# Attention units reordered behind their slabs: transposes, scores two units ahead, values

## Chip, cores and metric

One NeuronCore of one Trainium2 chip. The metric is the device time of one execution in microseconds (us); it is given as the median of repeated runs.

## What is computed

Two transformer-like blocks in a row, 512 tokens by 1024 channels, all in float32. Cut to the parts that matter here:

```python
# block 1: 8 query heads, 2 key/value heads, window of one block back
h = rmsnorm(x); q, k, v, u, g_attn, g_ssm = split(h @ w_in)
y_attn = sliding_window_attention(q, k, v) @ w_attn_branch     # 128 queries x 256 keys
z = s5_ssm(u) ...; x = x + rmsnorm(merged @ w_out); x = x + rmsnorm(relu(h @ w_ff_in)**2 @ w_ff_out)
# block 2: 16 query heads, 4 key/value heads, one block back and one forth
u, g_lru, q, k, v, z = split(rmsnorm(x) @ w_in)
uc = conv4(u)                                                  # depthwise, along the tokens
y_a = (rg_lru(uc, forward) + rg_lru(uc, backward)) * gelu(g_lru)
y_b = banded_attention(q, k, v)                                # 128 queries x up to 384 keys
x = x + (gates * (y_a, y_b)) @ w_out; x = x + (silu(gate) * up) @ w_ffn_out; rmsnorm(x)
```

In both attentions: probs = exp(scores + bias - max) / (sum + sink), out = probs @ v.

## The kernel before

**Weights as slabs.** All large products are done in three passes of a reduced float32 type: a weight is split into a high and a low part, and so is the activation, and hi*hi, hi*lo and lo*hi are summed in a PSUM bank (L1620 to L1622). Weights come as slabs of eight 128x128 tiles. SyncE loads slab n into `raw`; ScalarE copies it to `w_hi` (`split`, L488); VectorE subtracts to make `w_lo` (`split`, L930); TensorE then runs `gemm` over it: 24 matmuls of 128x512. Both splits run two slabs ahead.

**Engines and queues.** Each of the four engines executes a list written out by hand, strictly in that order, with semaphore waits between the lists. TensorE's work in an attention is `attention` from L1795, ScalarE's is `attention` from L639, VectorE's is `attention` from L1187. There is no planner.

**A unit.** An attention is cut into units of 128 queries by four heads: 8 units in the first attention, 16 in the second. A unit has 1 to 3 chunks of 128 keys: in the first attention 1 for units 0 and 1 and 2 for the rest, in the second 2 for units 0 to 3 and 12 to 15, and 3 for units 4 to 11. A unit u goes through

- scores S(u): four products on TensorE (L1804), one for each head;
- `logits(u)` on VectorE: bias and scores added, head by head (L1198, L1201), the row maximum (L1208), three small steps; it first waits until unit u-2, whose buffer it takes, is transposed (L1193);
- `exponentials(u)` on ScalarE (L651, L654);
- `inverse_sums(u)` and `scaled_probs(u)` on VectorE (L1217 to L1225);
- transposes T(u) on TensorE (L1826), four for each chunk, into PSUM banks 3 and 4 in turn; ScalarE copies each chunk to `pt` (`probs_t`, L673);
- values V(u): products of `pt` with v into bank 5 (L1837), taken out by ScalarE (`take_outputs`, L662 or L664), in the first attention also by VectorE (L1232).

**What lies between the units.** `between(u)` on TensorE is slab number u of another part of the network: the `gate_s` slabs in the first attention; in the second the 16 slabs `u2`, even ones of the convolution's input, odd ones of the gelu's input, and then one slab of the next stage. All of them are summed in bank 0 of `gp`. The counterpart on ScalarE is `gate(u)`: for an even slab of the second attention it takes the bank to `tmp` (L561); for an odd slab it first waits for the convolution of the slab before and makes its high part (`a_hi`, L777 and L778), and then takes the bank through gelu (L561). On VectorE `between(u)` splits a slab (L930) and then, for an even slab, runs the convolution (L1437 to L1442), or, for an odd one, makes its low part (`a_low`, L965).

**The order before.** TensorE, in loop step u: T(u), with S(u+2) behind the second chunk, then the slab u+1, then V(u). So a slab lies between T(u) and V(u). ScalarE, step u: `take_outputs(u-1)`, the first two chunks of `probs_t(u)`, `exponentials(u+1)`, the third chunk, `split`, `gate(u+1)`. VectorE, step u: `logits(u+2)`, `inverse_sums(u+1)`, `scaled_probs(u+1)`, `between(u+1)`; this list is not touched by the change:

```python
                for u in range(n):                 # L1243
                    if A.name and u:
                        outputs_low(u - 1)
                    if u + 2 < n:
                        logits(u + 2)
                    if u + 1 < n:
                        inverse_sums(u + 1)
                        scaled_probs(u + 1)
                        between(u + 1)
```

Of the kernel before, what the change touches and what calls it, by code (L numbers as in the profile page):

```python
# [22 lines left out]
ACT = mybir.ActivationFunctionType  # L23
AX = mybir.AxisListType

P = 128
# [103 lines left out]
def build(nc, slabs, params, s5p, s5bt, s5b, s5c, bias1, nd2, x_in, out):  # L130

    ctx = ExitStack()
    with ctx:
# [3 lines left out]
        def sem(name):  # L137
            return ctx.enter_context(nc.semaphore(name))
# [100 lines left out]
        def raw(n):  # L239
            return raw_fixed[:, RAW_BUF[n], :] if RAW_BUF[n] < RAW else raw_late  # L240

        gp = ctx.enter_context(nc.psum_tensor("gp", [P, 2, T], F32))
        mp = ctx.enter_context(nc.psum_tensor("mp", [P, 6, T], F32))
# [42 lines left out]
        inv_ready, pt_done, pt_ready = sem("inverse_sums"), sem("probs_transposed"), sem("probs_t_ready")  # L286
        probs_ready = sem("probs_scaled")
        at_done, at_copied = sem("attention_done"), sem("attention_copied")
# [119 lines left out]
        def by_heads(v):  # L408
            return v.rearrange("p (h q) -> p h q", h=2)
# [68 lines left out]
        def _(act):  # L478
            S = Tally(act, act_step)

            def split(n):

                if n >= NSLAB:
                    return
                act.wait_ge(s_raw[RAW_BUF[n]], 16 * RAW_USE[n])
                if n >= RING:
                    act.wait_ge(half_done, 2 * (n - RING + 1))
                nc.scalar.activation(w_hi[:, n % RING, :], raw(n), ACT.Copy).then_inc(w_hi_ready, 1)  # L488
# [116 lines left out]
            def z_chunk(ct):  # L605

                act.wait_ge(y_done, ct + 1)
                nc.scalar.activation(U[:, ct, :].rearrange("p (b s) -> p s b", s=STEP),
                                     mp[:, Y_BANK[ct], :].rearrange("p (s b) -> p s b", s=STEP), ACT.Gelu_apprx_tanh).then_inc(z_val, 1)
                act.wait_ge(z_val, ct + 1)  # L610
                nc.scalar.activation(h_hi[:, 4 + ct, :], U[:, ct, :], ACT.Copy).then_inc(h_hi_ready, 1)
# [5 lines left out]
            n = SLAB["k"]  # L617
# [21 lines left out]
            def attention(A, slab0, gate, values_late=False):  # L639

                def keep_values():
                    for pp in range(A.pairs):
                        act.wait_ge(vt_done, pp + 1 + (A.u0 > 0))
                        nc.scalar.activation(A.vt[:, pp, :, :].rearrange("p a b -> p (a b)"), mp[:, 3 + pp, :],
                                             ACT.Copy).then_inc(vt_ready, 1)

                def exponentials(u):
                    row = mini[u % 3]
                    lo, hi = A.span(u)
                    act.wait_ge(nb_ready, A.u0 + u + 1)  # L650
                    nc.scalar.activation(row[:, 3, :], row[:, 2, :], ACT.Exp)  # L651
                    for h in range(4):
                        L = A.logit[u % 2][:, h, lo:hi]
                        ins = nc.scalar.activation(L, L, ACT.Exp, bias=row[:, 1, h:h + 1], scale=1.0 / A.units_of_logit,  # L654
                                                   accum_out=row[:, 4, h:h + 1])
                    ins.then_inc(ex_done, 1)

                def take_outputs(u):
                    act.wait_ge(at_done, A.u0 + u + 1)
                    o = by_heads(mp[:, 5, 0:2 * P])  # L660
                    if A.name:
                        nc.scalar.activation(A.of_heads(h_hi, u), o, ACT.Copy).then_inc(h_hi_ready, 1)  # L662
                    else:
                        nc.scalar.activation(A.of_heads(A.q, u), o, ACT.Copy).then_inc(at_copied, 1)  # L664

                n = len(A.units)
                if not values_late:
                    keep_values()
                    split(slab0 + AHEAD)
                def probs_t(u, some):  # L670
                    for g, j, _ in A.chunks[u][some]:
                        act.wait_ge(pt_done, g + 1)
                        nc.scalar.activation(A.pt[:, j, :], mp[:, 3 + g % 2, :], ACT.Copy).then_inc(pt_ready, 1)  # L673

                exponentials(0)
                if values_late:
                    keep_values()
                    split(slab0 + AHEAD)
                gate(0)
                for u in range(n):  # L680
                    if u:
                        take_outputs(u - 1)
                    probs_t(u, slice(0, 2))
                    if u + 1 < n:
                        exponentials(u + 1)
                    probs_t(u, slice(2, 3))
                    if u + 1 < n:
                        split(slab0 + u + 1 + AHEAD)
                        gate(u + 1)
                take_outputs(n - 1)  # L690
                if A.name:
                    z_chunk(CT - 1)

            def gate_s(u):
                take("gate_s", u, gate2[u], func=ACT.Tanh, scale=0.5)

            attention(att1, SLAB["gate_s"], gate_s)


# [71 lines left out]
            def inputs2(u):  # L771
# [6 lines left out]
                nc.scalar.activation(a_hi[:, m, :], UC[:, m, :], ACT.Copy).then_inc(a_hi_ready, 1)  # L778
                take("u2", u, G2[:, m, :], func=ACT.Gelu_apprx_tanh)
            attention(att2, SLAB["u2"], inputs2, values_late=True)  # L780


# [820 lines left out]
        def _(pe):  # L1603
# [48 lines left out]
            def h(t):  # L1652
                return h_hi[:, t, :]
# [141 lines left out]
            def attention(A, between, begin=None):  # L1795
                def scores(u):
                    b, pp, _ = A.units[u]
                    lo, hi = A.span(u)
                    k_lo, k_hi = A.keys(u)
                    for i, p, h4, _ in A.lanes(u):  # L1800
                        rows = slice(HD * p, HD * p + HD)
                        if A.u0 + u:
                            pe.wait_ge(lane_read, 4 * (A.u0 + u - 1) + i + 1)
                        pe.matmul(A.scores(i)[:, lo:hi], A.q[rows, 4 * pp + h4, b * P:(b + 1) * P],  # L1804
                                  A.kt[rows, A.k0 + pp, k_lo:k_hi], start=True, stop=True).then_inc(sc_done, 1)

                n = len(A.units)
                if begin:
                    begin(scores)
                else:  # L1810
                    scores(0)
                    between(0)
                    scores(1)
                if A.name:
                    pe.wait_ge(z_val, CT - 1)
                pe.wait_ge(vt_ready, A.pairs + (A.u0 > 0))
                for u in range(n):
                    b, pp, _ = A.units[u]
                    pe.wait_ge(probs_ready, A.u0 + u + 1)
                    for x, (g, j, kb) in enumerate(A.chunks[u]):  # L1820
                        if x == 2 and u + 2 < n:
                            scores(u + 2)
                        if g >= 2:
                            pe.wait_ge(pt_ready, g - 1)
                        for h in range(4):
                            ins = pe.transpose(mp[:, 3 + g % 2, h * P:(h + 1) * P],  # L1826
                                               A.logit[u % 2][:, h, j * P:(j + 1) * P], ident)
                        ins.then_inc(pt_done, 1)
                    if u + 2 < n and len(A.chunks[u]) < 3:
                        scores(u + 2)  # L1830
                    between(u + 1)
                    if u:
                        pe.wait_ge(*((h_lo_ready, H_AT["y1"] + u) if A.name else (at_copied, u)))
                    for x, (g, j, kb) in enumerate(A.chunks[u]):
                        pe.wait_ge(pt_ready, g + 1)
                        for p in range(2):
                            ins = pe.matmul(mp[HD * p:HD * p + HD, 5, 0:2 * P], A.vt[:, pp, kb, HD * p:HD * p + HD],  # L1837
                                            A.pt[:, j, 2 * P * p:2 * P * (p + 1)], start=x == 0,
                                            stop=x == len(A.chunks[u]) - 1, skip_group_check=True)
                    ins.then_inc(at_done, 1)  # L1840
# [3 lines left out]
            for _ in range(WARM):  # L1844
                ins = pe.matmul(mp[:, 4, :], w_hi[:, RING - 1, 0:P], h(DC - 1), start=True, stop=True)
# [93 lines left out]
            def inputs2(u):  # L1939
# [4 lines left out]
                else:  # L1944
                    pe.wait_ge(lane_read, 4 * (att2.u0 + len(att2.units)))
                    mix_slab(STAGE[0])

            attention(att2, inputs2, begin2)

            def recurrence_gates(j):  # L1950
# [235 lines left out]
```

## Time and profile before

| | us |
|---|---|
| median of 3 runs | 1446.48 (1443.98 to 1447.82) |
| the profiled execution, its own time | 1445.74 |
| its span in the profile | 1443.8 |
| TensorE busy | 1412.9 (98%) |
| VectorE busy | 894.9 (62%) |
| ScalarE busy | 620.0 (43%) |
| mean granted TensorE clock, share of full | 0.993 |

The time of an execution is its span and about 2 us around it. A busy TensorE is one that has a matmul in flight: matmuls overlap, so the distance from one start to the next is what a matmul costs. In a timeline a row gives the start, the length, the engine and line, and how many instructions were merged; in square brackets stands the idle time before it and what ended that. PEld rows are weight loads.

### The profile page before, as it was taken

The page shows a single profiled execution, that of the slowest core. Times are in us where ns is not written, and L with a number is a line of the kernel's source. Part 1 is how long each engine was busy: PE and PEld are TensorE (multiplying, and loading weights), DVE is VectorE, ACT ScalarE, POOL GpSimd, SP SyncE. Part 2 cuts the span into 40 slices and gives each one's busy share as a digit, 9 for nine tenths or more (in the row PEclk, how much of TensorE's full clock was granted, in tenths as well). Part 3 has the DMA queues.
Part 4 walks back from the last instruction along what each step waited for, and adds up shares of the span by engine and source line. Part 5 has one row for each costly group of instructions (what it writes and reads, how often), then busy time and mean ns, then how long its engine had stood idle before and what let it go on. Part 6 is the DMA issues. An engine that isn't in the chain of part 4 may idle for free.

```text
span 1443.8 us, 17522 instructions
## 1 busy us (share of the span) xinstructions
PE 1412.9 (98%) x7110; PEld 1138.7 (79%) x7110; DVE 894.9 (62%) x1316; ACT 620.0 (43%) x988; POOL 1.9 (0%) x7
## 2 busy tenths in 40 slices
PE   8999999999999999999999999999999999999997
PEld 6776777787788888887787777778888888888886
DVE  7988864757635354354668888479964443453446
ACT  5473553433322222133336787788652321331232
POOL 0000000000000000000000000000000000000000
PEclk9999999999999999999999999999999999999999
DMA  5222224231333323233132121323233333233223
GB/s 197 88 59 84 64 62 143 74 108 58 107 98 96 108 89 103 88 91 104 54 102 74 44 59 59 103 73 102 88 103 102 88 103 98 92 102 103 88 88 102
DMA packets 37983, 131.60 MB, mean 91 GB/s; under 512 B 4448, under 2 KB 6752, under 8 KB 37648
## 3 DMA queue, kind: packets, MB, share of 16 engines
q1 hardware_dynamic: 37008, 127.02, 28.8%
q0 software_dynamic: 352, 3.34, 0.6%
q8 instruction: 56, 0.92, 0.3%
q10 hardware_dynamic: 544, 0.13, 0.0%
q14 instruction: 23, 0.19, 0.0%
HBM read 128.39 MB, written 2.10 MB: 90 GB/s over the span
## 4 chain that ended last, share of the span: by engine, by line
PE 84%; DVE 8%; ACT 5%; issue 2%; DMA 0%; SPq 0%; DVEq 0%; ACTq 0%
PE gp L1620 23%; PE gp L1622 23%; PE gp L1621 22%; PE mp L1826 2%; PE mp L1837 2%; PE mp L1804 2%; DVE w_lo L930 1%; ACT w_hi L488 1%; PE mp L1716 1%; PE mp L1718 1%; PE mp L1717 1%; PE mp L1620 1%; PE mp L1621 1%; PE mp L1622 1%; PE mp L1778 1%
## 5 line engine op out<-in xcount | busy, mean ns | idle before, releaser
L1620 PE MATMUL gp<-h_hi,w_hi 128*128 128x512 f32 x944 | 371.3, 393 | 4.5 <-DVE w_lo L1007 2.5
L1621 PE MATMUL gp<-h_lo,w_hi 128*128 128x512 f32 x944 | 368.8, 391 | 0.0
L1622 PE MATMUL gp<-h_hi,w_lo 128*128 128x512 f32 x944 | 368.7, 391 | 0.0
L930 DVE TENSOR_TENSOR w_lo<-raw,w_hi 128x1024 fp32r<-128x1024 f32 x201 | 245.5, 1223 | 125.5 <-ACT w_hi L488 125.1
L488 ACT ACTIVATE w_hi<-raw 128x1024 fp32r<-128x1024 f32 x201 | 210.5, 1051 | 135.0 <-PE gp L1622 88.2
L1620 PE MATMUL gp<-a_hi,w_hi 128*128 128x512 f32 x652 | 256.4, 393 | 2.3 <-DVE w_lo L930 1.6
L1622 PE MATMUL gp<-a_hi,w_lo 128*128 128x512 f32 x652 | 254.2, 390 | 0.0
L1621 PE MATMUL gp<-a_lo,w_hi 128*128 128x512 f32 x652 | 254.1, 390 | 0.0
L1620 PEld LDWEIGHTS gp<-h_hi,w_hi 128*128 128x128 f32 x944 | 177.6, 188 | 45.7 <-issue 3.6
L1622 PEld LDWEIGHTS gp<-h_hi,w_lo 128*128 128x128 f32 x944 | 177.8, 188 | 37.4
L1621 PEld LDWEIGHTS gp<-h_lo,w_hi 128*128 128x128 f32 x944 | 177.8, 188 | 35.9
L1620 PEld LDWEIGHTS gp<-a_hi,w_hi 128*128 128x128 f32 x652 | 122.5, 188 | 31.2 <-issue 3.9
L1622 PEld LDWEIGHTS gp<-a_hi,w_lo 128*128 128x128 f32 x652 | 122.5, 188 | 25.7
L1621 PEld LDWEIGHTS gp<-a_lo,w_hi 128*128 128x128 f32 x652 | 122.5, 188 | 24.7
L742 ACT ACTIVATE h_hi<-arena 128x512 fp32r<-128x512 f32 x32 | 20.2, 633 | 134.4 <-DVE arena L1345 134.4
L1551 DVE TENSOR_TENSOR arena<-gp,R 128x512 f32<-128x512 f32 x44 | 30.5, 692 | 68.9 <-PE gp L1622 68.8
L896 ACT ACTIVATE a_hi<-arena 128x512 fp32r<-128x512 f32 x22 | 13.9, 633 | 99.5 <-DVE arena L1554 99.5
L1372 DVE TENSOR_TENSOR arena<-arena,gp 128x512 f32<-128x512 f32 x24 | 16.5, 688 | 63.7 <-PE gp L1622 63.7
L930 DVE TENSOR_TENSOR w_lo<-arena,w_hi 128x1024 fp32r<-128x1024 f32 x30 | 36.7, 1224 | 29.8 <-ACT w_hi L488 29.8
L561 ACT ACTIVATE arena<-gp 128x512 f32<-128x512 f32 x37 | 22.0, 596 | 76.0 <-PE gp L1622 62.5
L654 ACT ACTIVATE arena<-arena 128x256 f32<-128x256 f32 (+2 forms) x96 | 50.0, 527 | 0.0
L893 ACT ACTIVATE arena<-arena 128x512 f32<-128x512 f32 x22 | 13.9, 632 | 82.2 <-DVE arena L1551 82.2
(301 smaller groups left out, 1666.6 us busy)
## 6 DMA issues: line engine op xcount, KB each, us to landing
raw<-slabs SPq DMA_DIRECT2D x201, 512.0 KB, 3.5
arena<-slabs SPq DMA_DIRECT2D x30, 512.0 KB, 3.5
arena<-x_in POOLq DMA_DIRECT2D x1, 2048.0 KB, 8.3
out_t<-arena SPq DMA_DIRECT2D x8, 256.0 KB, 2.3
arena<-x_in SPq DMA_DIRECT2D x3, 512.0 KB, 7.4
arena<-bias POOLq DMA_DIRECT2D x1, 1024.0 KB, 5.2
arena<-x_in SPq DMA_DIRECT2D x2, 256.0 KB, 4.2
raw<-slabs SPq DMA_DIRECT2D x2, 256.0 KB, 4.8
```

Of the source, the lines that this page charges most:

```text
L488: nc.scalar.activation(w_hi[:, n % RING, :], raw(n), ACT.Copy).then_inc(w_hi_ready, 1)
L561: nc.scalar.activation(dst, bank(name, m) if src is None else src, func, scale=scale).then_inc(out_read, 1)
L654: ins = nc.scalar.activation(L, L, ACT.Exp, bias=row[:, 1, h:h + 1], scale=1.0 / A.units_of_logit, accum_out=row[:, 4, h:h + 1])
L742: nc.scalar.activation(h_hi[:, k, :], fbuf[k % 2], ACT.Copy).then_inc(h_hi_ready, 1)
L930: TT(w_lo[:, n % RING, :], raw(n), w_hi[:, n % RING, :].bitcast(F32), ALU.subtract).then_inc(w_lo_ready, 1)
L1551: TT(tmp[e], take("ff2", s0 + 2 * c + e), R[:, :], ALU.mult).then_inc(out_read, 1)
L1620: pe.matmul(dst, hi, x_hi(t), start=t == 0, stop=False)
L1621: pe.matmul(dst, hi, x_lo(t), start=False, stop=False)
L1622: ins = pe.matmul(dst, lo, x_hi(t), start=False, stop=t == tiles - 1)
L1804: pe.matmul(A.scores(i)[:, lo:hi], A.q[rows, 4 * pp + h4, b * P:(b + 1) * P], A.kt[rows, A.k0 + pp, k_lo:k_hi], start=True, stop=True).the ...
L1826: ins = pe.transpose(mp[:, 3 + g % 2, h * P:(h + 1) * P], A.logit[u % 2][:, h, j * P:(j + 1) * P], ident)
L1837: ins = pe.matmul(mp[HD * p:HD * p + HD, 5, 0:2 * P], A.vt[:, pp, kb, HD * p:HD * p + HD], A.pt[:, j, 2 * P * p:2 * P * (p + 1)], start=x ...
```

## The change

TensorE: the slab u+1 goes ahead of T(u); all chunks of T(u) are issued together, the third into bank 5, behind a wait until ScalarE has taken V(u-1) from it; then S(u+2); then V(u), behind one wait for all of `probs_t(u)`. ScalarE: `split`, `exponentials(u+1)` and `gate(u+1)` go ahead of `probs_t(u)`, which copies all chunks in one go.

```diff
@@ ScalarE, attention @@
-                def probs_t(u, some):
-                    for g, j, _ in A.chunks[u][some]:
+                def probs_t(u):
+                    for x, (g, j, _) in enumerate(A.chunks[u]):
                         act.wait_ge(pt_done, g + 1)
-                        nc.scalar.activation(A.pt[:, j, :], mp[:, 3 + g % 2, :], ACT.Copy).then_inc(pt_ready, 1)
+                        nc.scalar.activation(A.pt[:, j, :], mp[:, 3 + x, :], ACT.Copy).then_inc(pt_ready, 1)
...
                 for u in range(n):
                     if u:
                         take_outputs(u - 1)
-                    probs_t(u, slice(0, 2))
-                    if u + 1 < n:
-                        exponentials(u + 1)
-                    probs_t(u, slice(2, 3))
                     if u + 1 < n:
                         split(slab0 + u + 1 + AHEAD)
+                        exponentials(u + 1)
                         gate(u + 1)
+                    probs_t(u)
@@ TensorE, attention @@
                 for u in range(n):
                     b, pp, _ = A.units[u]
+                    between(u + 1)
                     pe.wait_ge(probs_ready, A.u0 + u + 1)
                     for x, (g, j, kb) in enumerate(A.chunks[u]):
-                        if x == 2 and u + 2 < n:
-                            scores(u + 2)
-                        if g >= 2:
-                            pe.wait_ge(pt_ready, g - 1)
+                        if x == 2 and u:
+                            pe.wait_ge(at_copied, u)
                         for h in range(4):
-                            ins = pe.transpose(mp[:, 3 + g % 2, h * P:(h + 1) * P],
+                            ins = pe.transpose(mp[:, 3 + x, h * P:(h + 1) * P],
                                                A.logit[u % 2][:, h, j * P:(j + 1) * P], ident)
                         ins.then_inc(pt_done, 1)
-                    if u + 2 < n and len(A.chunks[u]) < 3:
+                    if u + 2 < n:
                         scores(u + 2)
-                    between(u + 1)
                     if u:
                         pe.wait_ge(*((h_lo_ready, H_AT["y1"] + u) if A.name else (at_copied, u)))
+                    pe.wait_ge(pt_ready, A.chunks[u][-1][0] + 1)
                     for x, (g, j, kb) in enumerate(A.chunks[u]):
-                        pe.wait_ge(pt_ready, g + 1)
                         for p in range(2):
                             ins = pe.matmul(mp[HD * p:HD * p + HD, 5, 0:2 * P], A.vt[:, pp, kb, HD * p:HD * p + HD],
```

## Rows read from the trace of the kernel before

**Rows 1.** The page: engines, and the chain of waits that ended last.
```profile
PE 1412.9 (98%) x7110; PEld 1138.7 (79%) x7110; DVE 894.9 (62%) x1316; ACT 620.0 (43%) x988; POOL 1.9 (0%) x7
...
PE 84%; DVE 8%; ACT 5%; issue 2%; DMA 0%; SPq 0%; DVEq 0%; ACTq 0%
```

**Rows 2.** Timeline of TensorE, second attention, a unit of three chunks (start us, us).
```profile
817.42 0.39 PE L1622 MATMUL gp<-h_hi,w_lo 128*128 128x512 f32 x1
817.74 1.52 PE L1837 MATMUL mp<-arena 128*64 128x256 f32 x12
819.19 1.09 PE L1826 MATMUL mp<-par,arena 128*128 128x128 f32 x8
820.21 1.23 PE L1804 MATMUL mp<-arena 64*128 64x384 f32 x5
...
821.70 0.66 PE L1826 MATMUL mp<-par,arena 128*128 128x128 f32 x4
822.12 0.48 PE L1620 MATMUL gp<-h_hi,w_hi 128*128 128x512 f32 x1
...
827.45 0.39 PE L1622 MATMUL gp<-h_hi,w_lo 128*128 128x512 f32 x1
```

**Rows 3.** Timeline, two chunks: the unit whose transposes follow a slab, and the next.
```profile
773.03 0.39 PE L1622 MATMUL gp<-h_hi,w_lo 128*128 128x512 f32 x1
...
773.26 1.04 PE L1826 MATMUL mp<-par,arena 128*128 128x128 f32 x8
...
774.23 0.91 PE L1804 MATMUL mp<-arena 64*128 64x256 f32 x5
...
783.00 0.91 PE L1804 MATMUL mp<-arena 64*128 64x256 f32 x5
...
783.81 1.08 DVE L1201 SCALAR_TENSOR_TENSOR arena<-arena,mp 128x256 f32<-128x256 f32 x3 [0.43 <-PE mp L1804]
...
784.07 0.50 PE L1620 MATMUL gp<-h_hi,w_hi 128*128 128x512 f32 x1
...
789.42 0.39 PE L1622 MATMUL gp<-h_hi,w_lo 128*128 128x512 f32 x1
```

**Rows 4.** Timeline of ScalarE, second attention, behind an even slab's end (827.45).
```profile
827.87 0.60 ACT L561 ACTIVATE arena<-gp 128x512 f32<-128x512 f32 x1 [1.56 <-PE gp L1622]
...
829.90 1.08 ACT L673 ACTIVATE arena<-mp 128x512 f32<-128x512 f32 x2 [0.20 <-PE mp L1826]
...
834.79 0.63 ACT L778 ACTIVATE a_hi<-arena 128x512 fp32r<-128x512 f32 x1
835.43 1.28 ACT L561 ACT_TABLE_LOAD   x1
```

**Rows 5.** Timeline of VectorE: two chunks (from 787.28), three chunks (from 822.40).
```profile
787.28 0.16 DVE L1217 TENSOR_TENSOR arena<-arena 128x4 f32<-128x4 f32 x1 [0.21 <-ACT arena L654]
...
788.75 1.22 DVE L930 TENSOR_TENSOR w_lo<-raw,w_hi 128x1024 fp32r<-128x1024 f32 x1
...
822.40 1.48 DVE L1201 SCALAR_TENSOR_TENSOR arena<-arena,mp 128x384 f32<-128x384 f32 x3 [2.24 <-PE mp L1826]
...
828.38 1.22 DVE L930 TENSOR_TENSOR w_lo<-raw,w_hi 128x1024 fp32r<-128x1024 f32 x1
...
832.42 1.02 DVE L1201 SCALAR_TENSOR_TENSOR arena<-arena,mp 128x384 f32<-128x384 f32 x2
```

**Rows 6.** TensorE behind a pause; stretches (PE, PEld, DVE, ACT, POOL busy, PEclk, DMA); half clock.
```profile
114.89 3.71 PE L1778 MATMUL mp<-arena 32*32 32x512 f32 x32 [2.65 <-DVE arena L1122]
...
114.00:116.00 2.00, 1.11 (x8) 0.39 (x12) 2.00 (x7) 1.95 (x7) 0.00 (x0) 0.56 0.42 90
116.00:118.00 2.00, 2.00 (x19) 0.51 (x15) 1.97 (x3) 1.20 (x1) 0.00 (x0) 0.58 0.43 172
...
25.51 0.62 PE L1620 MATMUL mp<-h_hi,w_hi 128*128 128x512 f32 x1
26.77 0.63 PE L1620 MATMUL mp<-h_hi,w_hi 128*128 128x512 f32 x1
```

## The prediction

> **What bounds the kernel now.** I read the page first: TensorE is busy 98% of the span and carries 84% of the chain that ended last, VectorE 8%, ScalarE 5% [rows 1]. Then the timeline of TensorE through the second attention, where the change does most of its work. The units repeat to the hundredth, and no row inside one shows a wait for another engine. A unit of three chunks costs 827.45 - 817.42 = 10.03 us, from the last matmul of one slab to the last of the next [rows 2]. So the attentions are bound by TensorE, and the other two engines matter only if something of theirs comes late. Third, the timelines of ScalarE and VectorE beside it [rows 4, 5]. VectorE has no pause from 822.40, where its logits start, until 832.42, where the next unit's start: 10.02 us, a whole unit. With a convolution in it VectorE has no room; it recovers in the odd units.
>
> **What TensorE gains.** Costs are distances from start to start. Three chunks before: slab to values 0.32, values 1.45, eight transposes 1.02, scores 1.49, four transposes 0.42, slab 5.33, together 10.03 [rows 2]. After: slab to transposes 0.23 and eight of them 0.97 [rows 3], four more 1.09 - 0.66 = 0.43 and scores 1.49 and values 1.45 [rows 2], slab 5.35 (784.07 to 789.42 [rows 3], where it stands behind another group than transposes): 9.92. Gain 0.11. I take the drain behind a moved group as the one in these rows, where it has another successor. Two chunks: values and transposes 1.02 each (one chunk less, or as in rows 2), scores 1.07 [rows 3]; before 0.32 + 1.02 + 1.02 + 1.07 + 5.35 = 8.78, after 0.23 + 0.97 + 1.07 + 1.02 + 5.35 = 8.64. Gain 0.14. Over the 16 units some 2 us.
>
> The Trainium skill has a rule against this gain: in "TensorE: Matmul & The Clock Gate", section "The mechanism", a weight load overlaps matmuls in flight only when its row group differs. Transposes and slab use the same rows; by that rule a transpose would start 0.32 behind the slab like the values do, and 24 units would be 2.2 us dearer. The trace disagrees: 773.26 is 0.23 behind 773.03, the step inside a slab [rows 3].
>
> **What TensorE loses at the ends.** (a) Second attention, start: slab 1 follows slab 0 at once, in the same bank. ScalarE takes that bank 0.42 behind the slab's last start and needs 0.60 [rows 2, 4], so slab 1 starts about 1.1 behind instead of 0.23: 0.9. (b) The last two units have no scores between transposes and values, and before the slab hid the copies. Take at +0.42, then copies 0.5 apart, the second ends at +2.0 [rows 4], where transposes alone would let values start at +1.5. Adding all 16 steps up from 773.03 puts the end 1.3 us behind that of before, the gain of 2 us included. The first attention comes out even in the same sum: shorter units and a start wait less, given back by (b). For both ends I take bounds of -2 and +3.
>
> **What moves on the other engines: the main term.** On TensorE S(u+2) now stands behind the slab u+1, where it stood ahead of it. VectorE's list is unchanged: `logits(u+1)` comes ahead of the convolution of slab u. Before, those scores were there long before slab u ended, and the convolution ended 832.42 - 827.45 = 5.0 us behind its slab [rows 2, 5]. Now they are issued behind slab u and T(u-1), so a whole round of logits, sums and scaling lies between a slab and its convolution. And on ScalarE `gate(u+1)`, which waits for that convolution (L777), now stands ahead of `probs_t(u)`, for which V(u) waits. ScalarE can't pass it. Times from the last matmul start of the even slab u, three chunks (u = 6, 8):
>
> - transposes +0.23, scores +1.63; logits start 783.81 - 783.00 = 0.81 behind scores of two chunks [rows 3], for wider ones I estimate 1.0: +2.64.
> - logits, sums and scaling 828.38 - 822.40 = 5.98, split and convolution 4.04 [rows 5]. It ends at +12.66.
> - ScalarE [rows 4]: high part 0.64, table load 1.28 (behind the high part in the list), gelu take 0.5, two copies 1.0, the third to its end 0.60; 0.1 for hand-overs (an estimate): 4.15. V(u) starts at +16.81.
> - Without that wait it would start at 9.92 + 0.23 + 1.40 + 1.49 = +13.04. Stall 3.8 us, and TensorE's list has nothing for it in that time.
>
> The other even units differ by widths (scores belong to unit u+2, logits to u+1; logits, sums and scaling of two chunks are 788.75 - 783.81 less 0.2 of waiting, 4.7 [rows 3, 5]; a copy less is 0.5): u = 2: 3.0, u = 4: 4.2, u = 10: 4.2, u = 12: 3.0, u = 14: 3.6. Unit 0 has none: its convolution stands ahead of VectorE's loop. Seven stalls, 25.6 us. The odd units have none, their gate is one take. A stall doesn't heal, since the next chain counts from a slab that is as late as the stall made it.
>
> The first attention has no convolution; its gate is one tanh take at +0.42, its copies end at +2.0 and its scores at +2.3: no stall.
>
> What else is moved: no DMA is added. SyncE's loads wait for `w_lo` two slabs ahead, and ScalarE's split goes ahead of the exponentials, earlier if anything; cover gone, a late slab would show as a wait at L1620. The new wait ahead of the third chunk is for a take of bank 5 a slab ago: nothing.
>
> **TensorE's clock.** TensorE was idle for 2.65 us until 114.89, and from 114 to 118 its granted clock was 0.56 and 0.58 of full: about 3.4 us at 1.2 instead of 2.4 GHz [rows 6]. My stalls are longer than that one. At half clock three slab matmuls take 26.77 - 25.51 = 1.26 us [rows 6] instead of 0.68. Those 3.4 us, wholly in slab work, cost 1.6; when they begin inside the stall, less. I take 0.9 for each of seven, 6.3, with bounds 0 and 11.
>
> **Sum.** 1445.74 + 1.3 + 25.6 + 6.3 = 1478.9. The profiled execution lies 0.7 below the median of the runs, well inside their spread; I predict 1479.
>
> The Trainium skill, "ScalarE: Activation LUTs", section "Terms", gives a table load some 2.7 us; by that the seven chains would be 1.4 us longer each and the time some 1489. The trace has 1.28 [rows 4], and the sum goes by that.
>
> **Rivals.**
> (A) Not slower: the order works as written and nothing on ScalarE comes late. Place: `gate(u+1)` at even u. It decides if the convolution ends before 13.04 - 4.15 = +8.9. For it: ScalarE is busy 43% and VectorE 62% [rows 1]. Against: the order written out, 3.8 us past that point. Time 1445.7 + 1.3 = 1447. Chance 0.06.
> (B) The clock stays low for two such stretches behind each stall, as transposes, scores and a pause lie together: 3.2 x 7 instead of 6.3, 1495; in half of them, 1487. Against: behind 118 it was back at once. Chance 0.08.
> (C) Shorter stalls: the table load is done inside ScalarE's wait for the convolution (1.3 less each, 9 in all) and the clock holds: 1445.7 + 1.3 + 16.6 = 1464. Against: it stands behind the high part [rows 4]. Chance 0.06.
> (D) Faster: the 0.3 us drains around the small groups go in each of 24 units, and no stall: 1439. Chance 0.01.
> The forecast has 0.79; its own bounds are 1471 and 1484 for the clock and 3 more either way for the ends.
>
> **How the numbers follow.** The range 1464 to 1490 reaches from (C) to the milder half of (B), and leaves out (A), (D) and the worse half of (B). About 0.3% (4.3 us) is what a measurement of this kernel can tell from no change. Slower: forecast, (B) and (C), 0.93. Same: (A), 0.06. Faster: (D), 0.01.
>
> **What would show it.** Right: in the even units from 2 of the second attention TensorE idle 3 to 4 us ahead of the values, ended by a copy of ScalarE; the convolution's last step ending 12 to 13 us behind its slab; high part, table load, gelu and copies without a gap behind it; odd units of 9.9 us; seven dips of the clock; transposes 0.23 behind each slab; the first attention as long as before. Wrong: copies about 1 us behind the slab in even units too, or the convolution done before the next slab is.

## The result, and the profile after

| | before | after |
|---|---|---|
| median of 4 runs, us | 1445.6 (1443.98 to 1447.82) | 1483.89 (1482.84 to 1485.27) |
| profiled execution, its own time | 1445.74 | 1484.7 |
| its span | 1443.8 | 1482.7 |
| mean granted TensorE clock | 0.993 | 0.985 |

The median before counts one run more than the table ahead of the prediction. The kernel is slower by 38.3 us: 1.0274 times as long, interval 1.0261 to 1.0287. The forecast was 1479, its range 1464 to 1490.

The page of the kernel after, its busy times and the chain that ended last, and one of its costliest groups:

```profile
PE 1425.2 (96%) x7110; PEld 1150.3 (78%) x7110; DVE 893.6 (60%) x1316; ACT 620.1 (42%) x988; POOL 1.9 (0%) x7
...
PE 80%; DVE 11%; ACT 7%; issue 2%; DMA 0%; ACTq 0%; DVEq 0%
...
L1833 PE MATMUL mp<-arena 128*64 128x256 f32 x216 | 35.2, 460 | 28.8 <-ACT arena L673 28.8
```

Against [rows 1], VectorE and ScalarE do the same work and carry 3% and 2% more of the chain. The group is the values V(u): TensorE was idle for 28.8 us ahead of them, and ScalarE's copies to `pt` (L673) ended those waits. TensorE's busy time rose too, by 12.3 us, with as many instructions: that is mostly the clock, further down.

Where the time lies, stage by stage, each attention from the first matmul of S(1) to the last of its values: the first takes 61.7 us before and 62.0 after, the second 154.99 before and 195.98 after, 41.0 more. The stage between them takes 0.5 more, and what follows the second 522.2 in both. The stage ahead of the first, which the change doesn't touch, was 2.9 us shorter in the execution profiled after (its clock was 1.00 over the first 60 us and 0.94 before).

**An even unit after**, second attention, u = 6, the timeline of all engines; its slab's last matmul started at 834.46:

```profile
844.61 1.47 PE L1823 MATMUL mp<-par,arena 128*128 128x128 f32 x12
846.01 1.23 PE L1802 MATMUL mp<-arena 64*128 64x384 f32 x5
846.37 0.75 DVE L1440 SCALAR_TENSOR_TENSOR arena<-arena,par 128x511 f32<-128x511 f32 x1
...
847.15 0.63 ACT L776 ACTIVATE a_hi<-arena 128x512 fp32r<-128x512 f32 x1 [3.07 <-DVE arena L1440]
847.80 1.28 ACT L561 ACT_TABLE_LOAD   x1
849.10 0.60 ACT L561 ACTIVATE arena<-gp 128x512 f32<-128x512 f32 x1
849.59 1.57 ACT L673 ACTIVATE arena<-mp 128x512 f32<-128x512 f32 x3
851.31 2.83 PE L1833 MATMUL mp<-arena 128*64 128x256 f32 x12 [3.74 <-ACT arena L673]
```

Read it from the bottom. The values wait for the third copy; the copies stand without a gap behind gelu take, table load and high part; the high part waited 3.07 us for the convolution, whose last step ended at 847.12. The last matmul of the slab behind which the transposes stand had started at 844.38. This is [rows 4] with `probs_t` at the other end of the list.

**An odd unit after**, u = 7, timeline of TensorE:

```profile
859.52 0.39 PE L1620 MATMUL gp<-h_hi,w_lo 128*128 128x512 f32 x1
859.75 1.47 PE L1823 MATMUL mp<-par,arena 128*128 128x128 f32 x12
861.15 1.23 PE L1802 MATMUL mp<-arena 64*128 64x384 f32 x5
862.64 1.52 PE L1833 MATMUL mp<-arena 128*64 128x256 f32 x12
864.09 0.50 PE L1618 MATMUL gp<-h_hi,w_hi 128*128 128x512 f32 x1
```

It is what the change wants: transposes 0.23 behind the slab, no wait, the next slab ending at 869.43, 9.91 us on, against 10.03 in [rows 2].

**The clock**, busy time by stretches of 2 us (columns as in [rows 6]), first around the values of u = 2, which start at 800.42, then of u = 6, which start at 851.31:

```profile
798.00:800.00 2.00, 0.00 (x0) 0.00 (x0) 1.97 (x3) 1.99 (x4) 0.00 (x0) 0.93 0.00 0
800.00:802.00 2.00, 1.58 (x8) 0.85 (x8) 1.83 (x8) 0.27 (x1) 0.00 (x0) 0.50 0.03 8
802.00:804.00 2.00, 2.00 (x6) 1.39 (x5) 2.00 (x5) 1.55 (x3) 0.00 (x0) 0.50 0.00 0
804.00:806.00 2.00, 2.00 (x6) 1.52 (x6) 0.42 (x1) 1.99 (x5) 0.00 (x0) 0.50 0.56 137
806.00:808.00 2.00, 2.00 (x9) 1.64 (x8) 0.00 (x0) 1.67 (x6) 0.00 (x0) 0.87 0.31 125
...
850.00:852.00 2.00, 0.69 (x4) 0.57 (x6) 1.83 (x7) 1.16 (x3) 0.00 (x0) 0.73 0.00 0
852.00:854.00 2.00, 2.00 (x11) 0.84 (x7) 2.00 (x5) 0.00 (x0) 0.00 (x0) 0.50 0.00 0
854.00:856.00 2.00, 2.00 (x10) 1.64 (x9) 0.83 (x2) 1.81 (x3) 0.00 (x0) 0.92 0.41 78
```

A stretch of 2 us at a granted clock c holds (1 - c) x 4 us at 1.2 instead of 2.4 GHz. So u = 2 has (0.07 + 3 x 0.50 + 0.13) x 4 = 6.8 us at half clock and u = 6 (0.27 + 0.50 + 0.08) x 4 = 3.4. Such an unbroken time at half clock is called a dip. That of u = 2 begins 0.7 us ahead of its values and that of u = 6 0.4 ahead; over the seven units the start lies between 1.6 us ahead of the values (u = 8) and 1.0 behind their start (u = 4). So most of each dip, or all of it, lies in work and not in the pause.

| unit | V(u) late by, us: predicted | measured | at half clock | lost in V(u) and the slab behind |
|---|---|---|---|---|
| 2 | 3.0 | 3.07 | 6.8 | 2.87 |
| 4 | 4.2 | 4.24 | 3.4 | 1.61 |
| 6 | 3.8 | 3.81 | 3.4 | 1.42 |
| 8 | 3.8 | 3.82 | 6.8 | 2.46 |
| 10 | 4.2 | 4.24 | 3.4 | 1.47 |
| 12 | 3.0 | 3.06 | 3.4 | 1.59 |
| 14 | 3.6 | 3.65 | 6.8 | 2.57 |
| sum | 25.6 | 25.9 | 34.1 | 14.0 |

Late is the step from the last scores matmul to the first values matmul, less the 0.41 (or 0.31, by the scores' width) that the same step takes in odd units; u = 14 has no scores and is counted from the last matmul of its slab, 5.75 (942.11 to 947.86) less the 2.10 that the same step takes in u = 15, where only take and copies stand in it. Lost is the time from the first values matmul to the last matmul of the next slab, less that of a unit with as many chunks and no stall: for u = 6, 859.52 - 851.31 = 8.21 against 869.43 - 862.64 = 6.79 in u = 7. Stalls and clock are 39.9 of the 41.0 us; 1.1 is left for the ends and the gain of the transposes, where 1.3 stood.

### The profile page after: what moved, and what is told of

Read it like the earlier page. It is cut to its first block, busy times and chain, and to the rows that moved or that the text cites. A ratio compares the mean times of both kernels' runs of the same rounds, so it can differ in the third digit from the quotient of the medians.

```text
span 1482.7 us, 17500 instructions
## 1 busy us (share of the span) xinstructions
PE 1425.2 (96%) x7110; PEld 1150.3 (78%) x7110; DVE 893.6 (60%) x1316; ACT 620.1 (42%) x988; POOL 1.9 (0%) x7
## 4 chain that ended last, share of the span: by engine, by line
PE 80%; DVE 11%; ACT 7%; issue 2%; DMA 0%; ACTq 0%; DVEq 0%
PE gp L1618 22%; PE gp L1619 22%; PE gp L1620 22%; DVE w_lo L928 2%; PE mp L1833 2%; ACT w_hi L488 1%; PE mp L1802 1%; PE mp L1823 1%; PE mp L1714 1%; PE mp L1716 1%; PE mp L1715 1%; DVE arena L1199 1%; ACT arena L673 1%; ACT L561 1%; PE mp L1618 1%
## 5 line engine op out<-in xcount | busy, mean ns | idle before, releaser
L1833 PE MATMUL mp<-arena 128*64 128x256 f32 x216 | 35.2, 460 | 28.8 <-ACT arena L673 28.8
L1199 DVE SCALAR_TENSOR_TENSOR arena<-arena,mp 128x256 f32<-128x256 f32 (+1 forms) x48 | 20.5, 482 | 52.9 <-PE mp L1802 52.9
L1833 PEld LDWEIGHTS mp<-arena 128*64 128x64 f32 x216 | 16.7, 157 | 43.6 <-issue 39.1
```

What stands on the lines that cost most here:

```text
L1199: STT(out=L[:, slot, lo:hi], in0=nd8[:, lo:hi], scalar=8.0 * 2.0 ** (-8.0 * (head + 1) / 16), in1=sc, op0=ALU.mult, op1=ALU.add).then_inc( ...
```

## The experiments

The theory: ScalarE's list makes the copies of `probs_t(u)` wait for the convolution, and the pauses that follow cost TensorE its clock too. Rivals: that the convolution itself (VectorE's order) is what has to be mended, that the third chunk's bank and its wait cost, or that the clock only pays for a different mix of work. Times are compared with the kernel before as it ran beside each.

**e1_copies_first.** The whole of `gate(u+1)` behind `probs_t(u)`:

```diff
                         exponentials(u + 1)
-                        gate(u + 1)
                     probs_t(u)
+                    if u + 1 < n:
+                        gate(u + 1)
```

> The changed kernel with one thing moved on ScalarE: the copies of the transposed probabilities go ahead of the gate of the next slab (still behind the exponentials). My theory (the values wait because the copies stand behind the gate, which waits for the convolution): the values of even units start without a pause, but the gelu take of the odd slab now ends late and the next slab, which needs its bank, waits 0.8 to 1.6 us ahead of L1618 in seven units. Sum: 1445.6 + 1.3 for the ends + 7.5 = 1454, and no stretch of half clock in the second attention. Rival (the values wait because no slab covers the copies any more, whatever the gate does): pauses ahead of the values of 3 us or more stay, 1475 to 1484.

Measured: 1453.98 us (1453.17 to 1456.47), ratio 1.007 (1.0054 to 1.0086). From S(1) to the last values the second attention is 8.9 us longer than before, no longer 41.0, and has no stretch of low clock. Groups by line in its second attention, 757 to 930 us:

```profile
L1619 PE MATMUL gp<-h_hi,w_hi 128*128 128x512 f32 x136 | 54.8, 403 | 8.2 <-ACT arena L561 8.2
...
L1834 PE MATMUL mp<-arena 128*64 128x256 f32 x160 | 20.8, 389 | 1.7 <-ACT arena L673 1.7
```

Its timeline of TensorE at an even unit:

```profile
840.47 1.51 PE L1834 MATMUL mp<-arena 128*64 128x256 f32 x12
...
842.79 0.47 PE L1619 MATMUL gp<-h_hi,w_hi 128*128 128x512 f32 x1 [0.81 <-ACT arena L561]
```

The stall of 26 us ahead of the values is gone and a smaller one has taken its place. The values go at once; the next slab now waits until ScalarE's take (L561) has freed bank 0, because that take still stands behind the convolution, the high part and the table load. Seven such waits of 0.8 to 1.3 us.

**e2_high_part_last.** Only the high part of the convolution's result, with its wait, goes behind the copies; the gelu take stays ahead of them:

```diff
                     probs_t(u)
+                    if not A.name and u % 2 == 0:
+                        high_part(u + 1)
...
+                take("u2", u, G2[:, m, :], func=ACT.Gelu_apprx_tanh)
+
+            def high_part(u):
+                m = u // 2
                 act.wait_ge(h_val, V_AT["uc"] + m + 1)
                 nc.scalar.activation(a_hi[:, m, :], UC[:, m, :], ACT.Copy).then_inc(a_hi_ready, 1)
-                take("u2", u, G2[:, m, :], func=ACT.Gelu_apprx_tanh)
```

> The changed kernel with only the high part of the convolution (eight copies, with their wait for the convolution) moved behind the copies of the transposed probabilities on ScalarE; the gelu take stays ahead of them. My theory: it is that one wait which holds everything. All seven pauses go, the table load is done while the slab runs, no half-clock stretch in the second attention: 1445.6 + 1.3 = 1447, within 0.3% of the kernel before. Rival (the gate's take and table load, or VectorE's later list, would stall TensorE anyway): 1455 or more.

Measured: 1447.04 us (1444.73 to 1449.98, 12 runs), ratio 1.0021 (1.0011 to 1.0031). That is 36.9 us less than the kernel after and still 2.9 more than the kernel before beside it, where 1.3 were expected: of the 41.0 us of the second attention, 38.5 come back by moving one copy. No dip is left in it. Its group of the values, second attention:

```profile
L1838 PE MATMUL mp<-arena 128*64 128x256 f32 x160 | 20.8, 388 | 2.7 <-ACT arena L673 2.6
```

Its timeline of TensorE and ScalarE around the slab whose last matmul starts at 831.53:

```profile
831.25 1.28 ACT L561 ACT_TABLE_LOAD   x1
831.53 0.39 PE L1625 MATMUL gp<-h_hi,w_lo 128*128 128x512 f32 x1
...
832.54 0.60 ACT L561 ACTIVATE arena<-gp 128x512 f32<-128x512 f32 x1
833.04 1.57 ACT L673 ACTIVATE arena<-mp 128x512 f32<-128x512 f32 x3
834.47 0.65 ACT L782 ACTIVATE a_hi<-arena 128x512 fp32r<-128x512 f32 x1
834.75 1.52 PE L1838 MATMUL mp<-arena 128*64 128x256 f32 x12
```

Same instructions as in u = 6 above, the high part last, and the values wait 0.1 us instead of 3.8. The table load begins before the slab has ended, so part of its 1.28 us is hidden. So the wait inside the list is the cause of the stalls; of the work in it, what no longer stands in the way is the high part and that hidden part of the load. What is left, 2.5 us of the attention, is the copies and the take: the steps to the values in u = 4 and 10 are 0.94 and 0.84 (normal 0.41 and 0.31), those of the last two units 1.16 and 1.10, and slab 1 starts 1.17 behind slab 0.

**e3_fill_pauses.** The kernel after with products that nobody reads, into bank 5, in the pauses of u = 2, 12 and 14. It adds work and leaves none out:

```diff
+                    if not A.name and u and u % 2 == 0 and len(A.chunks[u]) == 2:
+                        ahead = SLAB["u2"] + u + 2
+                        pe.wait_ge(w_lo_ready, ahead + 1)
+                        for _ in range(12 if u + 2 < n else 18):
+                            pe.matmul(mp[:, 5, :], w_hi[:, ahead % RING, 0:P], h_hi[:, 0, :], start=True, stop=True)
                     pe.wait_ge(pt_ready, A.chunks[u][-1][0] + 1)
```

> The changed kernel, with products that nobody reads laid into the pauses of the three even units of two chunks (u = 2, 12, 14: 12, 12 and 18 matmuls of 128x512 into the values' bank ahead of the values). They end before the copies do, so the pauses themselves stay. My theory (a pause also costs by the half-speed stretch it brings): these three stretches of half clock go, the other four stay; in the profile of the changed kernel the three cost 2.9, 1.6 and 2.6 us, so 7 us less: 1477. Rival (the slab behind a pause is slow for another reason, or the dips come from elsewhere): 1482 to 1485, dips as before.

Measured: 1479.35 us (1478.49 to 1480.76), ratio 1.0244 (1.0228 to 1.026), 4.5 us less than the kernel after, where 7 were expected (its second attention is 5.9 us shorter). Its timeline of TensorE at u = 2, the unread products first:

```profile
798.57 3.06 PE L1834 MATMUL mp<-h_hi,w_hi 128*128 128x512 f32 x12
801.55 1.08 PE L1838 MATMUL mp<-arena 128*64 128x256 f32 x8
```

The stretches of 2 us there:

```profile
798.00:800.00 2.00, 2.00 (x10) 1.21 (x9) 1.90 (x4) 1.97 (x3) 0.00 (x0) 1.00 0.06 23
800.00:802.00 2.00, 2.00 (x12) 1.32 (x12) 1.93 (x3) 1.49 (x3) 0.00 (x0) 1.00 0.00 0
802.00:804.00 2.00, 2.00 (x12) 1.34 (x9) 1.86 (x10) 1.32 (x2) 0.00 (x0) 1.00 0.00 0
```

ScalarE's chain is as late as before; only TensorE isn't idle. The clock stays at 1.00 there and nothing is lost behind the three units, where 2.87, 1.59 and 2.57 had been. The other four dips stay, and that of u = 4 now lasts 6.8 us and loses 2.73 instead of 1.61, so the sum falls by 5.7 and not by 7.0. The clock's part is therefore a loss of its own, on top of the stalls. It isn't the new mix of work: scores, transposes and values stand as they did.

**e4_early_table.** A one-column gelu ahead of the wait for the convolution brings the table in early:

```diff
                     return
+                S.run(nc.scalar.activation(col("pad"), col("eps"), ACT.Gelu_apprx_tanh))
                 act.wait_ge(h_val, V_AT["uc"] + m + 1)
```

> The changed kernel, with a gelu of a few numbers on ScalarE ahead of its wait for the convolution, so that the table load of 1.28 us is done inside that wait. Theory (table load is a link of the chain): each of seven pauses is 1.3 us shorter, 9 us less by that alone. The pauses left are 1.8 to 3.5 us; if they still bring the half clock, 1484 - 9 = 1475; if pauses that short do not, 1461 to 1464. Rival (the table load was hidden already): 1484.

Measured: 1469.47 us (1467.03 to 1470.95), ratio 1.0178 (1.016 to 1.0196), between the two numbers expected. Its timeline: the values of u = 4, ScalarE's list, the values of u = 6:

```profile
820.13 1.51 PE L1834 MATMUL mp<-arena 128*64 128x256 f32 x12 [2.81 <-ACT arena L673]
...
836.57 1.28 ACT L775 ACT_TABLE_LOAD   x1
...
839.68 0.63 ACT L777 ACTIVATE a_hi<-arena 128x512 fp32r<-128x512 f32 x1 [1.61 <-DVE arena L1441]
840.21 0.58 ACT L561 ACTIVATE arena<-gp 128x512 f32<-128x512 f32 x1
...
842.40 2.83 PE L1834 MATMUL mp<-arena 128*64 128x256 f32 x12 [2.37 <-ACT arena L673]
```

A stretch at each of the two:

```profile
820.00:822.00 2.00, 1.87 (x14) 1.30 (x15) 1.83 (x7) 0.32 (x2) 0.00 (x0) 1.00 0.03 8
842.00:844.00 2.00, 1.60 (x8) 1.14 (x10) 1.86 (x6) 0.26 (x1) 0.00 (x0) 0.53 0.00 0
```

Each pause is 1.37 us shorter, 9.6 in all: the table load was on the chain, with its measured 1.28 and one hand-over. Of seven dips four stay, each of 3.4 us, losing 6.1 where 14.0 had been lost. 9.6 + 7.9 = 17.5, and the span fell by 17.6, from 1482.7 to 1465.1.

**e5_bank_only.** The kernel before with one part of the change alone: the third chunk goes through bank 5, directly behind the first two, and the scores follow. With it goes the one wait for all copies ahead of the values.

```diff
-                        nc.scalar.activation(A.pt[:, j, :], mp[:, 3 + g % 2, :], ACT.Copy).then_inc(pt_ready, 1)
+                        nc.scalar.activation(A.pt[:, j, :], mp[:, 3 + g - A.chunks[u][0][0], :], ACT.Copy).then_inc(pt_ready, 1)
...
-                        if x == 2 and u + 2 < n:
-                            scores(u + 2)
-                        if g >= 2:
-                            pe.wait_ge(pt_ready, g - 1)
+                        if x == 2 and u:
+                            pe.wait_ge(at_copied, u)
...
-                    if u + 2 < n and len(A.chunks[u]) < 3:
+                    if u + 2 < n:
                         scores(u + 2)
```

> The kernel before with one part of the change alone: the third chunk's transposes go into the values' bank and directly behind the first two, so the scores are issued in one place, behind them; the slab stays between transposes and values as before. My theory: on TensorE the two small groups (eight transposes, scores, four transposes: 1.02 + 1.49 + 0.42 before the slab) become 1.45 + 1.49 and the slab's first step 0.02 more: nothing gained, nothing lost, 0.0 to 0.2 us over eight units; the wait for the bank is met 0.4 us ahead. Time within 0.1% of the kernel before. Rival (the bank is not free in time behind the values just ahead of the transposes): 0.5 to 1 us in each of eight units, 1450 to 1453.

Measured: 1445.07 us (11 runs) against 1444.82, ratio 1.0002 (0.9993 to 1.0011). Its timeline of TensorE:

```profile
819.46 1.53 PE L1824 MATMUL mp<-par,arena 128*128 128x128 f32 x12
820.92 1.23 PE L1804 MATMUL mp<-arena 64*128 64x384 f32 x5
822.41 0.50 PE L1620 MATMUL gp<-h_hi,w_hi 128*128 128x512 f32 x1
```

Twelve transposes in a row, no wait ahead of the third chunk, and an attention 0.35 us longer than before over its 16 units, where up to 0.2 was expected. Bank and wait are not where the 41 us come from.

**e6_conv_ahead.** The kernel after, with VectorE's list turned instead of ScalarE's:

```diff
+                    if not A.name and u + 1 < n:
+                        between(u + 1)
                     if u + 2 < n:
...
                         scaled_probs(u + 1)
-                        between(u + 1)
+                        if A.name:
+                            between(u + 1)
```

> The changed kernel, with VectorE's list altered in the second attention: the slab's split and the convolution go ahead of the logits, sums and scaling. Theory: the convolution then ends about 4 us behind its slab, 9 us earlier, but ScalarE reaches its wait late, since the exponentials ahead of it now get their logits 4 us behind the slab too: logits end at +8.2, exponentials at +10.8, high part and table load +12.7, gelu and copies +14.9, against +13.0 without any wait. So seven pauses of about 1.8 to 2.0 us stay: 1445.6 + 1.3 + 13 = 1460, and up to 1466 with half-speed stretches. Rival (the late convolution is the whole cause): no pauses, 1447.

Measured: 1460.89 us (1459.79 to 1463.59), ratio 1.0111 (1.0097 to 1.0125). Its timelines of ScalarE and TensorE at an even unit:

```profile
836.81 0.60 ACT L654 ACTIVATE arena<-arena 128x384 f32<-128x384 f32 x1
837.41 0.61 ACT L776 ACTIVATE a_hi<-arena 128x512 fp32r<-128x512 f32 x1
838.05 1.28 ACT L561 ACT_TABLE_LOAD   x1
...
839.83 1.57 ACT L673 ACTIVATE arena<-mp 128x512 f32<-128x512 f32 x3
841.55 1.52 PE L1836 MATMUL mp<-arena 128*64 128x256 f32 x12 [1.78 <-ACT arena L673]
```

The high part no longer waits for the convolution: it stands right behind the last exponential. But now the exponentials are late, since their logits come behind the convolution, and all of ScalarE's list still stands ahead of the copies. The steps to the values are 2.0 to 2.6 us (1.5 in u = 12, 3.3 in u = 14). VectorE has one round to do between two slabs; whichever part is done last, a ScalarE list that puts everything ahead of the copies hands that lateness to TensorE. Only one dip is left, behind u = 14, the longest pause.

**e7_last_slab.** e2 with the last slab between the transposes and the values of the last unit but one, so that it hides that unit's copies:

```diff
-                    between(u + 1)
+                    if A.name or u < n - 1:
+                        between(u + 1)
...
+                    if not A.name and u == n - 2:
+                        between(n)
```

> The kernel of e2_high_part_last with one more edit: at the end of the second attention the last slab goes between the transposes and the values of the last unit but one, as in the kernel before. Theory: the pause of 1.16 (0.85 above a plain change of groups) ahead of these values goes and no other comes: 0.85 us less than e2, 1446.2. Rival (the slab's bank is not free in time): the same as e2 within 0.2 us.

Measured: 1446.53 us (1444.94 to 1448.32, 11 runs), ratio 1.001 (1.0001 to 1.0019). TensorE at the last two units:

```profile
916.90 1.08 PE L1841 MATMUL mp<-arena 128*64 128x256 f32 x8
...
919.84 1.08 PE L1841 MATMUL mp<-arena 128*64 128x256 f32 x8 [0.83 <-ACT arena L673]
```

The first of them no longer waits, and the second attention is 1.0 us shorter than in e2 (1.5 longer than before). One of the two waits of the prediction's end term (b) is that one. The medians of e7 and e2 differ by 0.5 us, less than their spread, so the point rests on the attention's length in one trace of each. No version tried beats the kernel before.

## Why the prediction was right, point by point

- **TensorE is the bound, and a unit of three chunks gains 0.11.** Right: 9.91 measured, 9.92 worked out. The transposes start 0.23 behind the slab, as [rows 3] said and against the rule that the prediction weighed, from "TensorE: Matmul & The Clock Gate", section "The mechanism", of the Trainium skill.
- **Ends.** Right in size: slab 1 waits 0.8 for its bank, the last unit's values 0.83; with the gains 1.1 is left against 1.3.
- **The stalls, 25.6.** Right to 0.3 us in the sum and to 0.07 in every unit. The convolution of slab 6 ended at +12.66, as worked out, and the values started at +16.85 where +16.81 stood. (ScalarE's terms as they are written there add up to 4.12 and not to 4.15; 4.19 was measured.) Unit 0 and the odd units have none. The runs show the cause by its parts: high part behind the copies, no stalls (e2); the load out of the chain, 1.37 less each (e4); convolution earlier, another product late (e6); bank and its wait, 0.35 us in all (e5).
- **First attention as long as before.** Right, within 0.3 us.
- **Table load 1.28 or 2.7 us.** The row was right: e4 took a load out of each chain and gained 1.37, not the 2.7 of "ScalarE: Activation LUTs", section "Terms", of the Trainium skill.
- **The clock, 6.3 with bounds 0 and 11.** This term was mis-sized: it measured 14.0, outside its bounds. The step that failed is "when they begin inside the stall, less. I take 0.9 for each of seven". The low clock began late in the pause, 1.6 us ahead of the values at most, or behind it, so each dip of 3.4 us lost 1.4 to 1.6; and three of seven lasted 6.8 us and lost 2.5 to 2.9. The row behind the price would have given more: from the end of the pause at 114.89 to the next slab's first matmul at 120.39 the kernel before took 5.50 us, and the same work in the kernel after, without a dip (113.31 to 117.47), 4.16. That dip cost 1.34, not 0.9. Rival (B) had the doubling; its milder half, 1487, puts 14.4 on the clock, close to the 14.0 measured. It had a chance of 0.08 together with the worse half.
- **The sum.** The second attention lost 41.0 us where 33.2 stood, and nearly all of the 7.8 between them is the clock's 7.7. The first attention and the stage between the two add 0.8. That the forecast lies only 5.8 below the profiled execution (1484.7), and 4.9 below the median, is luck: the unchanged stage ahead of the first attention was 2.9 us shorter in the execution profiled after. About 1.4 of it is the dip at 114.89, which that execution doesn't have; the other 1.5 arose in the first 60 us, where the clock was 1.00 and 0.94 before. Why the clock differed is open.
- **The bounds.** The lower bound "1471" of the forecast doesn't follow from its terms: with nothing for the clock the sum is 1472.6. Neither the range nor the forecast rests on it.

Rival (A) fell: nothing on ScalarE was early enough. (C) fell twice: the table load stood behind the high part, and the clock didn't hold; e4 made its first half true, and its 1469.5 less the 6.1 of its four dips is (C)'s 1464 to within 1. (D) fell with the stalls.

## What to carry to other kernels

When work is moved on the queue of the bounding engine, write down for each wait in the other queues when what it waits for will now be ready, and what stands behind that wait in the same queue. Here TensorE's new order was sound (9.91 us a unit), and nearly all the loss came from one 0.6 us copy whose wait stood ahead of three copies that TensorE needed. Late products go last: moving that copy made the kernel after 36.9 us shorter, where hiding the table load gave 14 and turning VectorE's list 23.

Price a pause of the bounding engine at more than its length where it is long enough to bring a dip: here 25.9 us of pauses cost another 14.0 at half clock, while in e6 six pauses of 1.1 to 2.2 us idle cost only their length.

## What the runs showed of the hardware

The clock's answer to a pause doesn't follow from the pause's length alone. In e4 a pause of 2.81 us (u = 4) left the clock at 1.00 and one of 2.37 (u = 6) was followed by 3.4 us at half. The row on which the prediction's price rested behaves so too: before, the pause of 2.65 us ended at 114.89 and the clock fell to 0.56 [rows 6]. Here are the same pause (timeline) and the stretch behind it (windows) in e2, whose code is the same up to there:

```profile
113.28 2.36 PE L1781 MATMUL mp<-arena 32*32 32x512 f32 x32 [2.64 <-DVE arena L1125]
```

```profile
114.00:116.00 2.00, 2.00 (x44) 1.06 (x40) 1.97 (x3) 1.54 (x3) 0.00 (x0) 1.00 0.64 236
```

2.64 us idle and a clock of 1.00. In the second attentions of the runs, by TensorE's idle time: in e1 and e2 no pause brought a dip, and none was longer than 1.3 us. In e6 none of six from 1.1 to 2.2 us did, and the one of 3.0 did. In e4 neither of two of 1.6 did, and four of five from 2.4 to 3.1 did. All seven stalls in the kernel after did, from 2.99 us (u = 2) to 4.49 (u = 14), each with a dip of 3.4 or 6.8 us: the same 2.99 us idle brought 6.8 at u = 2 and 3.4 at u = 12. What decides between none, one and two was not found. In e3 work in the pause kept the clock up in three of three units, and the dip of u = 4, whose own pause was as long as before, lasted 6.8 us instead of 3.4; whether the filled pause ahead of it had a part in that is not shown.
